# Block inverses of a gated delta rule: one orientation through DRAM, the other by TensorE transposes, with two projection rows placed two tiles later

### Which function is being tuned?

```python
def chunk_gated_delta_rule(q, k, v, beta, g):
    ...
    lmat = jnp.where(strict, jnp.einsum('nbhid,nbhjd->nbhij', k_beta, kc) * decay, 0.0)
    eye = jnp.eye(c, dtype=jnp.float32)
    tmat = lax.linalg.triangular_solve(eye + lmat, jnp.broadcast_to(eye, lmat.shape),
                                       left_side=True, lower=True, unit_diagonal=True)
    u = jnp.einsum('nbhij,nbhjd->nbhid', tmat, v_beta)
    w = jnp.einsum('nbhij,nbhjd->nbhid', tmat, k_beta * jnp.exp(gc)[..., None])
    ...

def hybrid_layer(x, norm_g, w_in, gate_b, ...):
    h = rms_norm(x, norm_g)
    proj = jnp.einsum('btd,de->bte', h, w_in)
    (qa, ka, va, za, ba, aa, ub, zb, qc, kc, vc, zc, iq, ik, iw, gates) = split_columns(proj)
    ya = deltanet_branch(...)
    yb = pooling_branch(...)
    yc = sparse_attention_branch(...)
    ...
    return x + jnp.einsum('btd,de->bte', merged, w_out).astype(x.dtype)
```

### Which lines change?

Before, the inverted blocks went to DRAM twice, in two orders, and both tiles were filled from there. Now VectorE keeps them in the other order of their two indices (the column first), SyncE's queue alone writes that one form (three delta steps later than before, which in its program is behind the exchange of the sixth row) and reads it back one step later onto the diagonals of `XT0`. TensorE transposes the 16 tiles of `XT0` into banks 4 to 7, one delta step ahead of the first head's work, and ScalarE copies the banks into `X0`. ScalarE's own turned copy, its store and its loads are gone, and so is GpSimd's clearing of `X0`. Besides, the seventh and the eighth row of the loop each stand two tiles later, behind gates 17 and 18 and behind gates 19 and 20, and the last low half of the very first normalisation is made by VectorE and no longer by GpSimd.

```diff
@@ -42,8 +42,9 @@
 def rows_and_gates():
 
     out = [("gate", 4)]
-    for c in range(8):
+    for c in range(6):
         out += [("row", c), ("gate", 5 + 2 * c), ("gate", 6 + 2 * c)]
+    out += [("gate", 17), ("gate", 18), ("row", 6), ("gate", 19), ("gate", 20), ("row", 7)]
     return out + [("gate", j) for j in range(21, 24)]
 
 
@@ -307,13 +308,13 @@
 
 
 SHARED = {
-    "pe_heads": "dn_mm tp gl h_g h_kk dn_up on_up qk_up h_w h_kv h_r h_uw sc_w sc_s sc_o on_mm",
+    "pe_heads": "dn_mm tp gl h_xt h_g h_kk dn_up on_up qk_up h_w h_kv h_r h_uw sc_w sc_s sc_o on_mm",
     "pe_rows": "norm_mm qk_mm q2_mm k2_mm pl_mm lru_mm",
     "pe_attend": "sel_mm sp_s sp_t sp_o ns_s ns_t ns_o cm_s cm_t",
     "pe_compress": "ph_mm c_tr c_out ck_mm",
     "pe_tiles": "vtok vtok2 br nup",
     "act_small": "small_a lam_a f_sqa",
-    "act_heads": "dn_hi on_hi dn_sq dn_r on_sq on_r egl gexp h_eg h_dt h_vb h_xt",
+    "act_heads": "dn_hi on_hi dn_sq dn_r on_sq on_r egl gexp h_eg h_dt h_vb",
     "act_rows": "pl_p qk_sq qk_r qk_hi q2_sq q2_r k2_sq k2_r conv_0 conv2_0 conv_th zc_a pl_a ga_a gelu_a rec_a",
     "act_attend": "sel_r sp_e ns_e cm_e gs_a",
     "act_compress": "cg_a ck_sq ck_r",
@@ -668,7 +669,6 @@
     cd_d = consts[:, n_cst:cpack.n]
 
     blk_d = nc.dram_tensor("blocks", [16, 4, 32, 32], F32).ap()
-    inv_d = nc.dram_tensor("inverses", [16, 4, 32, 32], F32).ap()
     invt_d = nc.dram_tensor("inverses_t", [16, 4, 2, 512], F32).ap()
 
     xstack = ExitStack()
@@ -704,7 +704,7 @@
         L.kb, L.vb = [kv[:, e, :] for e in range(2)], [kv[:, 2 + e, :] for e in range(2)]
 
         L.M, L.inv = kv[:, 0:2, :].rearrange("p a (j i) -> p (a j) i", i=32), kv[:, 2:4, :]
-        L.X, L.XT = L.inv[:, 0, :].rearrange("p (i c) -> p i c", c=16), L.inv[:, 1, :].rearrange("p (c i) -> p c i", i=32)
+        L.X = L.inv[:, 0, :].rearrange("p (c i) -> p c i", i=32)
         L.aa4 = L.E + L.R
         L.aa4k = [L.aT[:, c, :, :].rearrange("p a b -> p (a b)") for c in range(4)]
         L.m8s = sb(f"m8s{l}", [128, 8], stack=dtmp)
@@ -722,7 +722,9 @@
         sb(f"dr_small{l}", [128, 80], stack=dr)
         sb(f"dr_q{l}", [128, 4, T], stack=dr)
         L.kfr, L.vfr = [sb(f"{n}fr{l}", [128, 4, T], F32R, stack=dr) for n in "kv"]
-        sb(f"dr_heads{l}", [128, 24 + 13 * 1024 + 8 + 640], stack=dr)
+        sb(f"dr_heads{l}", [128, 24 + 3 * 4 * T], stack=dr)
+        L.XT0r = sb(f"XT0r{l}", [128, 4, 4, 128], F32R, stack=dr)
+        sb(f"dr_behind{l}", [128, 5 * 1024 + 8 + 640], stack=dr)
         L.sq = [nacc, nr] + [sb(f"rsq{i}{l}", [128, T], stack=dr) for i in range(2)]
         dr.close()
         lr = ExitStack()
@@ -886,7 +888,7 @@
 
     def low(g, k):
 
-        return at("hl_pool", g, k) if g[0] == "n" and k % 4 == 3 else at("hl", g, k)
+        return at("hl_pool", g, k) if g[0] == "n" and k % 4 == 3 and (g, k) != (feeds["in"], 7) else at("hl", g, k)
 
     def merged(l, n, m):
 
@@ -1088,12 +1090,19 @@
                     blocks(o6, kT, lambda i: qT[:, sq4(i)])
                     blocks(o7, kT, lambda i: kT[:, sq4(i)]).then_inc(*sig("h_kk", l, h))
                 yield
-            yield from idle(INVERSE)
+            yield from idle(INVERSE - 1)
+            pe.wait_ge(*at("xt0", l, 3))
+            for h in range(4):
+                o = bank(4 + h, "x0", l, h)
+                for i in range(4):
+                    t = pe.tr(o[:, sq4(i)], L.XT0r[:, h, i, :], identr[:])
+                t.then_inc(*sig("h_xt", l, h))
+            yield
 
             def head(h, e):
                 s, flat = 4 + e, lambda a: a[:, h, :, :].rearrange("p a b -> p (a b)")
                 o = bank(s, "W", l, h)
-                pe.wait_ge(*at("x0", l, 3))
+                pe.wait_ge(*at(f"free{4 + h}", "x0", l, h))
                 pe.wait_ge(*at("h_n", l))
                 blocks(o, flat(L.lT), lambda i: L.X0[:, h, i, :]).then_inc(*sig("h_w", l, h))
                 yield
@@ -1108,8 +1117,7 @@
                     R = L.R[e] if n else flat(L.XT0)
                     o = bank(s, "R", l, h, n)
                     pe.wait_ge(*(at(f"free{s}", "R", l, h, n - 1) if n else at(f"free{s}", "W", l, h)))
-                    if n == 0:
-                        pe.wait_ge(*at("xt0", l, 3))
+
                     w = (128, 64, 32)[n]
                     for i in range(4):
                         c = slice(128 * i + 128 - w, 128 * i + 128)
@@ -1742,20 +1750,11 @@
                     ac.wait_ge(*at(f"free{4 + e}", "G", l, n))
                     ac.act(L.E[e][:], L.E[e][:], ACT.Exp).then_inc(*sig("h_dt", l, n))
                 yield
-            yield from idle(INVERSE - BACK + 6)
-            ac.wait_ge(*at("inv", l, 31))
-            ac.cp(L.XT, L.X.rearrange("p i c -> p c i")).then_inc(*sig("h_xt", l))
-            ac.wait_ge(*at("h_xt", l))
-            for f in range(2):
-                ac.dma(invt_d[:, :, f, :].rearrange("n q c -> (n q) c"), L.inv[64 * f:64 * f + 64, 1, :]).then_inc(*dma("inverses_t", l, f))
-            yield from idle(3)
-            ac.wait_ge(*at("x_zero", l, True))
-            ac.wait_ge(*at("inverses_t", l, 1))
-            for q in range(4):
-                r = slice(32 * q, 32 * q + 32)
-                ac.dma(L.XT0[r, :, :, r].rearrange("p h b i -> p (h b) i"),
-                       invt_d[:, q, :, :].rearrange("n f (c i) -> (f c) n i", i=32)).then_inc(*dma("xt0", l, q))
-            yield from idle(BACK - 9)
+            yield from idle(INVERSE - 1)
+            for h in range(4):
+                ac.wait_ge(*at("h_xt", l, h))
+                ac.cp(L.X0[:, h, :, :].rearrange("p a b -> p (a b)"), banks[4 + h][:]).then_inc(*sig(f"free{4 + h}", "x0", l, h))
+            yield
 
             def head(h, e):
                 s = 4 + e
@@ -2257,7 +2256,7 @@
                         dv.wait_ge(*at("hh", g, k - 4))
                         dv.wait_ge(*low(g, k - 4))
                     dv.stt(tmp[k % 4][:], x[:, k, :], K(norm_of[w], k), banks[7][:], ALU.mult, ALU.mult).then_inc(*sig("hb", w, k))
-                if k > 0 and (k - 1) % 4 != 3:
+                if k > 0 and ((k - 1) % 4 != 3 or (w == "in" and k == 8)):
                     low_half(hl[:, k - 1, :], tmp[(k - 1) % 4][:], hh[:, k - 1, :], g, k - 1)
             dv.wait_ge(*at("nr", w))
 
@@ -2417,8 +2416,8 @@
             prod, eye = L.E[0][:], L.inv[:, 0, :]
             dv.set(eye, 0.0).then_inc(*sig("inv", l, "zero"))
             dv.wait_ge(*at("inv", l, "zero"))
-            dv.set(eye[0:64, 0:256:17], 1.0)
-            dv.set(eye[64:128, 256:512:17], 1.0).then_inc(*sig("inv", l, 0))
+            dv.set(eye[0:64, 0:512:33], 1.0)
+            dv.set(eye[64:128, 16:512:33], 1.0).then_inc(*sig("inv", l, 0))
             yield from idle(INVERSE - BACK - 1 - len(CUTS))
             dv.wait_ge(*at("free7", "l", l, 3))
             dv.wait_ge(*at("blocks", l, 7))
@@ -2429,11 +2428,11 @@
             dv.wait_ge(*at("blocks_in", l, 1))
             for j in range(31):
                 n, w = 31 - j, min(j + 1, 16)
-                p = prod[:, 0:n * w].rearrange("p (i c) -> p i c", c=w)
+                p = prod[:, 0:n * w].rearrange("p (c i) -> p c i", i=n)
                 dv.wait_ge(*at("inv", l, j))
-                dv.tt(p, L.M[:, j, j + 1:32].unsqueeze(2).broadcast_to([128, n, w]), L.X[:, j, 0:w].unsqueeze(1).broadcast_to([128, n, w]), ALU.mult).then_inc(*sig("inv", l, "p", j))
+                dv.tt(p, L.M[:, j, j + 1:32].unsqueeze(1).broadcast_to([128, w, n]), L.X[:, 0:w, j].unsqueeze(2).broadcast_to([128, w, n]), ALU.mult).then_inc(*sig("inv", l, "p", j))
                 dv.wait_ge(*at("inv", l, "p", j))
-                dv.tt(L.X[:, j + 1:32, 0:w], L.X[:, j + 1:32, 0:w], p, ALU.subtract).then_inc(*sig("inv", l, j + 1))
+                dv.tt(L.X[:, 0:w, j + 1:32], L.X[:, 0:w, j + 1:32], p, ALU.subtract).then_inc(*sig("inv", l, j + 1))
                 if j in CUTS:
                     yield
             yield
@@ -3081,14 +3080,14 @@
                 take()
                 if j == 3 and w != "in":
                     low_part(3)
-            low_part(7)
+            if w != "in":
+                low_part(7)
             ahead(used[0] + AHEAD)
 
         def delta(l):
             L = layer[l]
-            for a in (L.X0, L.XT0):
-                gp.wait_ge(*at("quad", "gq", l, 0))
-                gp.set(a[:], 0.0).then_inc(*sig("x_zero", l, a is L.XT0))
+            gp.wait_ge(*at("quad", "gq", l, 0))
+            gp.set(L.XT0[:], 0.0).then_inc(*sig("x_zero", l))
             yield from idle(8)
             for n in range(5):
                 if n > 0:
@@ -3220,18 +3219,18 @@
             sp.wait_ge(*at("inv", l, 0))
             for f in range(2):
                 sp.dma(L.M[64 * f:64 * f + 64, :, :], blk_d.rearrange("n q j i -> (n q) j i")).then_inc(*dma("blocks_in", l, f))
-            yield from idle(INVERSE - BACK + 2)
+            yield from idle(INVERSE - BACK + 5)
 
             sp.wait_ge(*at("inv", l, 31))
             for f in range(2):
```

(12 more changed lines are left out.)

### What did one profiled run look like?

How to read it: one execution, slowest core, us unless ns; L and a number is a source line. 1 busy time by engine, 2 the same in 40 slices (tenths; PEclk the granted TensorE clock), 3 DMA queues, 4 the chain that set the end, 5 groups by cost and what they waited for, 6 DMA issues and landing times.

```text
span 1922.9 us, 25156 instructions
## 1 busy us (share of the span) xinstructions
PE 1907.8 (99%) x9674; PEld 1544.5 (80%) x9674; DVE 1195.3 (62%) x2078; ACT 905.1 (47%) x1415; POOL 708.9 (37%) x534
## 2 busy tenths in 40 slices
PE   9999999999999999999999999999999999999999
PEld 6878878777788878778777788777766788989989
DVE  6666756655745667666564747675544447867677
ACT  6453343343345454343344345587555445444453
POOL 5545432433355454432434455546222354000000
PEclk9999999999999999999999999999999999999999
DMA  5434442423535234532414545422211333323231
GB/s 203 129 114 150 130 134 82 155 75 113 195 106 174 99 115 148 164 105 67 165 66 137 186 148 151 160 84 88 69 55 56 117 103 121 113 74 123 86 110 66
DMA packets 94790, 227.70 MB, mean 118 GB/s; under 512 B 29936, under 2 KB 34032, under 8 KB 93360
## 3 DMA queue, kind: packets, MB, share of 16 engines
q1 hardware_dynamic: 88752, 222.95, 35.5%
q10 hardware_dynamic: 5920, 3.15, 0.6%
HBM read 193.95 MB, written 24.64 MB: 114 GB/s over the span
## 4 chain that ended last, share of the span: by engine, by line
PE 89%; DVE 6%; DMA 2%; ACT 1%; SPq 1%; issue 1%; POOL 0%; ACTq 0%; DVEq 0%
PE bank L466 88%; DVE kv L400 2%; DVE ER L400 2%; PE bank L470 1%; SPq L395 1%; DMA qk<-tmp 1%; DVE scs L425 1%; DMA kv<-blocks 1%; DMA inverses<-kv 0%; DVE m8s L422 0%; DVE tmp L410 0%; DMA st<-units 0%; DVE pads L410 0%; ACT wh L455 0%; DVE hl L400 0%
## 5 line engine op out<-in xcount | busy, mean ns | idle before, releaser
L400 POOL TENSOR_TENSOR wl<-st,wh 128x512 fp32r<-128x512 f32 x490 | 660.6, 1371 | 847.6 <-ACT wh L455 847.6
L466 PE MATMUL bank<-hh,wh 128*128 128x512 f32 x1616 | 649.1, 402 | 3.1 <-POOL wl L400 1.8
L466 PE MATMUL bank<-hh,wl 128*128 128x512 f32 x1616 | 629.1, 390 | 0.0
L466 PE MATMUL bank<-hl,wh 128*128 128x512 f32 x1616 | 628.9, 390 | 0.0
L455 ACT ACTIVATE wh<-st 128x1024 fp32r<-128x1024 f32 (+1 forms) x302 | 316.7, 1049 | 176.4 <-PE bank L466 126.1
L466 PEld LDWEIGHTS bank<-hh,wh 128*128 128x128 f32 x1616 | 303.3, 188 | 91.7 <-issue 24.9
L466 PEld LDWEIGHTS bank<-hl,wh 128*128 128x128 f32 x1616 | 303.6, 188 | 65.1 <-issue 5.0
L466 PEld LDWEIGHTS bank<-hh,wl 128*128 128x128 f32 x1616 | 303.3, 188 | 64.8
L400 DVE TENSOR_TENSOR xt<-xt,bank 128x512 f32<-128x512 f32 x80 | 54.9, 686 | 117.2 <-PE bank L466 117.2
L466 PE MATMUL bank<-fh,wh 128*128 128x256 f32 x448 | 126.8, 283 | 0.0
L466 PE MATMUL bank<-fl,wh 128*128 128x256 f32 x448 | 126.8, 283 | 0.0
(11 more groups left out here) (371 smaller groups left out, 2958.6 us busy)
## 6 DMA issues: line engine op xcount, KB each, us to landing
st<-units SPq DMA_DIRECT2D x300, 512.0 KB, 3.5
gates<-tmp SPq DMA_DIRECT2D x48, 256.0 KB, 3.6
gt<-gates SPq DMA_DIRECT2D x48, 256.0 KB, 3.6
pads<-tmp SPq DMA_DIRECT2D x32, 128.0 KB, 2.8
qk<-tmp SPq DMA_DIRECT2D x16, 256.0 KB, 4.3
x_scratch<-xt SPq DMA_DIRECT2D x2, 2048.0 KB, 8.5
xt<-x_scratch SPq DMA_DIRECT2D x2, 2048.0 KB, 8.3
ph<-phi SPq DMA_DIRECT2D x8, 512.0 KB, 4.7
```

The lines of the kernel that those rows point to most:

```text
L400: return NOTHING if self.e is None else self.e.tensor_tensor(out, a, b, op)
L466: return NOTHING if self.e is None else self.e.matmul(out, lhsT, rhs, start=start, stop=stop, skip_group_check=share)
```

### What were the times without the change?

| | |
|---|---|
| time, median of 3 runs | 1925.65 us (1925.04 to 1929.45) |
| time of the profiled execution | 1924.74 us |
| its span | 1922.9 us |
| TensorE busy | 1907.8 us (99%) |
| VectorE busy | 1195.3 us (62%) |
| ScalarE busy | 905.1 us (47%) |
| GpSimd busy | 708.9 us (37%) |
| granted TensorE clock | 0.999 |
| DMA queue 1 (SyncE's) | 88752 packets, 222.95 MB, 35.5% |
| DMA queue 10 (ScalarE's) | 5920 packets, 3.15 MB, 0.6% |

### What did the forecast say?

The prediction took TensorE to bound the kernel and summed -5.9 (old waits) + 2 (transposes) + 8.6 (wait for XT0) - 0.5 (low half at the start) to some +4 us: 1930 us, range 1924 to 1936.

### Faster or slower?

About level: a run takes 0.23% more time than it did.

| | before | after |
|---|---|---|
| time, median of 10 runs each, on the same chip | 1925.28 us | 1930.57 us |
| ratio, 95% interval | | 1.0023 [1.0015, 1.0032] |
| span of the profiled execution | 1922.9 us | 1928.9 us |
| mean granted TensorE clock | 0.999 | 0.996 |
| packets of DMA queue 1 / of queue 10 | 88752 / 5920 | 80816 / 1376 |

The kernel became slower by 0.23%, about 5.3 us.

A forecast was written before the change was run, and what follows sets the result against it.

The forecast's parts named there:

- TensorE sets the time: Whole kernel: TensorE is busy for 1907.8 of 1922.9 us, so only what changes its time counts.
- the old waits at a head's transposes: TensorE at a head's transposes, one wait in each layer for late ScalarE: claimed to end, -5.9 us in all.
- three causes together: Earlier exchanges, a later seventh row and no inverse traffic on ScalarE should end TensorE's wait at a head's transposes: -5.9 us.
- the wait for XT0: TensorE before the transposes: stands 3.5 to 6 us, taken as 4.3, in each layer: +8.6 us.
- The write and the reads: XT0's DRAM trip: write lands after about 4 to 5 us, four reads after 3.2 to 5.4; XT0 there at 236.5 to 239.
- VectorE's end of the inversion at 226.8 us: First layer: XT0's write can't start before VectorE is done at 226.8 us, which nothing in the change moves.
- The other side of the forecast: At XT0: write lands in 3.2 us, reads find quiet queues, wait 2 us or less, kernel about 1924 to 1925 us.
- the transposes: Added on TensorE: 16 of 128 columns in a layer, 0.06 us each, about 1 us a layer: +2 us.
- The first normalisation: At the start: VectorE making the low half saves perhaps 0.5 us.

### Why the forecast came out right, and which of its steps missed

The forecast was 1930 us, a loss of some 4 us, and the kernel took 1930.57 us, a ratio of 1.0023 [1.0015, 1.0032]. The main cause of the outcome: TensorE has to transpose XT0 before XT0 has come back from DRAM. It stands for 4.3 us in each layer (8.6 us in all) and then runs for 5.9 us at half clock, which costs 2.5 us more in each. With the transposes and the heads' work one step of the delta program later both went, and the kernel took 1917.9 us, 12.7 less. Against these costs stand the waits that the change took away.

**Right: TensorE sets the time.** It is busy for 99% of the span before and after, and what it gained and lost adds up, within 0.2 us, to the difference of the spans (the sum stands below).

**Right: the old waits at a head's transposes go (5.9 us), because the inverses' traffic no longer holds SyncE's queue and ScalarE.** The trace before shows the sixth row's exchange and the fifth row's store issued only behind that traffic, though VectorE had finished the fifth row at 228.8 us; after, the exchange goes out at 222.22 us, and TensorE has no such wait. The rows before:

```profile
235.31 1.14 SPq L395 DMA_DIRECT2D pads<-tmp  x2
...
237.17 0.67 SPq L395 DMA_DIRECT2D qk<-tmp  x1
```

The forecast named three causes together: earlier exchanges, a later seventh row, and no inverse traffic on ScalarE. The later row is none of them: the changed kernel with the old order took 1931.4 us (ratio 1.0024) and had no such wait, and the kernel before with the new order alone took 1925.8 us (0.9997) and kept its waits, one of 3.6 and one of 3.1 us, since the gate in the row's place needed a store from the same queue. The other two were not tried apart.

**Right in size, in part by luck: the wait for XT0, taken as 4.3 us a layer, was 4.3 us.** Errors of opposite sign cancelled in it. The write and the reads landed faster than forecast, in 2.4 us each where 4 to 5 and 3.2 to 5.4 were reckoned. In the kernel before, X0's write went out in pieces of 64 bytes; XT0's had pieces of 2 KB already, and it landed in 4.3 us. Neither XT0's write nor its reads have other pieces now; what is gone is the second set of transfers beside them. The page "DMA: Bandwidth & Descriptors" of the Trainium skill, section Specifications, asks for at least 512 B in a transfer for the line rate; the traces fit (29936 packets under 512 B before, 17456 after), but no run changed the size of the pieces alone, so how much of the faster landing it explains, through X0's small pieces beside XT0's transfers, stays open.

What took this gain back were two delays that the forecast denied or didn't see. It said that nothing moves VectorE's end of the inversion at 226.8 us; it ended at 228.2. In the kernel before, ScalarE stood still waiting for that end, so that it split no weights and GpSimd had nothing to do from 221.6 to 230.5 us. Freed, ScalarE feeds GpSimd, which then works beside the last steps of the inversion. VectorE and GpSimd in the first layer after:

```profile
223.89 2.58 POOL L401 TENSOR_TENSOR wl<-st,wh 128x512 fp32r<-128x512 f32 x2 [2.86 <-ACT wh L456]
...
223.84 0.23 DVE L401 TENSOR_TENSOR ER<-kv 128x80 f32<-128x80 f32 x1
224.10 1.22 DVE L401 TENSOR_TENSOR kv<-kv,ER 128x80 f32<-128x80 f32 x1
225.35 1.20 DVE L401 TENSOR_TENSOR ER<-kv 128x64 f32<-128x64 f32 x1
226.59 0.23 DVE L401 TENSOR_TENSOR kv<-kv,ER 128x64 f32<-128x64 f32 x1
...
228.78 1.81 DVE L411 SCALAR_TENSOR_TENSOR pads<-pads,col,tabs 128x512 f32<-128x512 f32 x1
230.62 1.66 DVE L401 TENSOR_TENSOR tmp<-tmp,pads 128x512 f32<-128x512 f32 x1
...
228.75 2.98 POOL L401 TENSOR_TENSOR wl<-st,wh 128x512 fp32r<-128x512 f32 x2 [2.28 <-ACT wh L456]
```

The same work in the kernel before, with GpSimd idle:

```profile
224.66 0.24 DVE L400 TENSOR_TENSOR kv<-kv,ER 128x80 f32<-128x80 f32 x1
224.94 0.23 DVE L400 TENSOR_TENSOR ER<-kv 128x64 f32<-128x64 f32 x1
...
227.36 0.74 DVE L410 SCALAR_TENSOR_TENSOR pads<-pads,col,tabs 128x512 f32<-128x512 f32 x1
228.14 0.69 DVE L400 TENSOR_TENSOR tmp<-tmp,pads 128x512 f32<-128x512 f32 x1
```

Two steps of the inversion of 0.23 us took 1.2 us, about the length of one of GpSimd's two instructions (2.58 / 2). That is 2 us on the path to XT0. The Trainium skill says in "SBUF — State Buffer", section SBUF: two separate sides, that the two engines share a pair of ports, held for a whole instruction by a GpSimd operation or by one of VectorE with two inputs in SBUF, while the other waits; the trace agrees.

The second delay is the store of the fifth row, which stands ahead of the reads in SyncE's queue and waits for VectorE's rotation of that row: the write had landed by about 231.2 us (issued at 228.7, 2.5 to land), and the reads went out at 232.74. It has the same origin as the first: the last two instructions of the rotation took 1.81 and 1.66 us beside GpSimd's next pair, where they took 0.74 and 0.69 before. The second layer shows both delays in the same sizes. The other side of the forecast, quiet queues and a wait of 2 us or less, had its conditions met and failed by these two delays; an estimate from them is a wait of 4.3 - 2.0 - 1.5 = 0.8 us without them. No run took GpSimd's work away from there, so that it slowed VectorE is read from the rows that stand side by side.

**Missed: a wait of 1.8 us in the second layer of the kernel before, which went as well.** TensorE waited there for GpSimd's low part of a weight. The row of the kernel before:

```profile
801.94 0.50 PE L466 MATMUL bank<-hh,wh 128*128 128x512 f32 x1 [1.82 <-POOL wl L400]
```

It was of the same origin: ScalarE stood for the inversion, then made its copy and its issues (795.68 to 798.2 us), and split the next weights late. After, no such wait is left. No run tried this alone.

**Mis-sized: the transposes.** Forecast as 1 us a layer from the columns of a tile (0.06 us each); at full clock, 16 of them took 1.3 us from the first's start to the next tile's (0.08 us each).

**Missed: the clock.** The forecast had no term for it. Behind the wait of 4.3 us TensorE ran at 0.50 of its clock for 5.9 us. The cause and the loss can be read from the kernel whose wait was filled with 16 matmuls that compute nothing of use: XT0 came at the same time, the clock stayed at 1.00, and the span fell by 5.9 us, to 1923.0. Of these, 4.9 are the transposes and the nine matmuls behind them (3.5 us a layer, where they took 6.0 and 5.9 at half clock); 1 us lies elsewhere and stays open. The kernel with the transposes one step later gives 5.0 for the same stretch. "TensorE: Matmul & The Clock Gate" in the Trainium skill, section What's actually happening, describes it as a gate that lets half the pulses through after idling and all of them once TensorE is busy again; the trace agrees: its two levels are 0.50 and 1.00.

The sum from the traces, in us. Gone: -5.9 (waits for ScalarE), -1.8 (wait for GpSimd), about -1.7 (half clock behind the old wait of 3.2: 4.4 us at 0.61, a loss of 4.4 x 0.39). Added: +8.6 (waits for XT0), +5.0 (half clock), +2.6 (transposes at full clock). The first normalisation, with its last low half on VectorE, brought some -0.6 (ScalarE's copy of the sixth row, ahead of everything else that the change moves on TensorE, starts at 221.60 us where it started at 222.16; the kernel with the filled wait has the same edit and starts it at 221.95, so this term is uncertain by some 0.3). This gives +6.2; the spans differ by 6.0. The miss on the clock (+3.3 net) and the transposes (+0.6) against the missed wait of 1.8 us leave +2.1 on a forecast of some +4. That the forecast stood so close to a measured +5.3 is luck in these steps: costs that it lacked or took too small were partly paid by a gain that it lacked.

### What carries over to other kernels?

When a product on the bounding engine is moved ahead in its fixed program, compare the time at which the program reaches it with the time at which its operand can be there, down the whole chain; here one step later turned a loss of 0.23% into a gain of 0.41%. Price an idle gap of TensorE at more than its length: the clock after it counts too, and when the gap can't be closed, filling it with matmuls may recover that part. And a stall taken off one engine (ScalarE here) can release work on others (GpSimd) that slows the very chain that is waited for.

### What did the hardware show that I had not expected?

- The granted clock stayed at 1.00 behind a wait of 2.75 us, fell to 0.50 behind waits of 3.17, 4.26 and 4.33 us (in the kernel before with the new order alone also behind 3.06 and 3.63), and stayed at 1.00 when the gap of 4.33 was filled all but 0.44 us.
- The price of the same wait varies: with the old order of rows, waits of 4.2 us were followed by stretches of about 6 us at a mean of 0.75, and in the changed kernel by 5.9 us at 0.50. Why the half clock lasted less long there stays open.
- The two transfers of 128 KB each that write the inverses landed in 2.2 to 2.5 us with no second such write beside them, and in 3.2 to 5.3 us in the kernel before, where two such writes ran at once.
- Small VectorE instructions beside GpSimd's took about 1 us longer each: 1.2 us instead of 0.23, and 1.81 and 1.66 instead of 0.74 and 0.69.
